# An operand ring of ten on ScalarE's queue, and a last stage without a barrier, in a hybrid decoder layer

### Which function is being tuned?

```python
xn = rms_norm(h, norm_g)
z = xn @ w_in                                   # 2048 -> 89 tiles of 128 columns
r, k, v, wd, ad = split(token_shift(z[:D_SHIFT]))
S, y = wkv7_scan(S0, r, decay(wd), k, v, ...)   # recurrence, in chunks of 64 tokens
ya = (group_norm(y) + bonus) * silu(g_r) @ w_proj_a
vn = layer_norm(vg)
yb = (u * chunk_spatial_mix(vn) * silu(g_g)) @ w_proj_b
m = sigmoid(gate_a) * ya + sigmoid(gate_b) * yb
out = rms_norm(h + m @ w_out, final_norm_g)
# further outputs: new recurrent states, new shift rows, vn of the sample
```

### Which lines change?

The ring has ten buffers in the middle stage: the four of before, and six tiles of the gating branch that are idle by then. The loads are asked for on ScalarE's queue: the first ten in the unit three before the renewing one, the other six during the renewing unit. The last stage is now a set of functions that each engine runs in the same block, right behind the middle stage. Its tiles lie in memory that the middle stage's tiles give back, except the buffers of its gates, which lie in `sgu_early`, the memory of the sample's states; SyncE asks for the first two pairs of gates as soon as those states are stored, then waits for all the stores. The first stage no longer waits for its stores at its end; GpSimd, ScalarE and VectorE wait for them at the start of the next block.

```diff
+RING = 10
 class Shared:
-        self.x_loaded = [sem(f"op_loaded{n}") for n in range(4)]
+        self.x_loaded = [sem(f"op_loaded{n}") for n in range(RING)]
+    def front_stored(self, engine):
+        for s in range(2):
+            engine.wait_ge(self.z_stored[s], 16 * ((NFRONT + 1 - s) // 2))
+    def ring_of(self, q):
+        return RING if q <= NPIECE else 4
+    def loads(self, q, k):
+        n = k % self.ring_of(q)
+        before = sum(len(range(n, KT, self.ring_of(p))) for p in range(1, q))
+        return before + k // self.ring_of(q) + 1
     def load_x(self, sp, q, k):
-        i, (at, w) = (q - 1) * KT + k, PIECES[q % NPIECE]
+        depth, (at, w) = self.ring_of(q), PIECES[q % NPIECE]
-        after(sp, self.x_ready, i - 3)
-        sp.dma_start(self.ring[k % 4][:, 0:w], src[:, at:at + w]).then_inc(self.x_loaded[k % 4], 16)
+        after(sp, self.x_ready, (q - 1) * KT + max(k - depth + 1, 0))
+        sp.dma_start(self.ring[k % depth][:, 0:w], src[:, at:at + w]).then_inc(self.x_loaded[k % depth], 16)
...
 # first stage, end of ScalarE's program
-                for s in range(2):
-                    act.wait_ge(stored[s], 16 * ((NFRONT + 1 - s) // 2))
...
 class Stream:
+    AHEAD = 3
+        sh.ring += [b[:, :] for b in (*self.vt, self.vsum, self.rs, self.mixed_sb, self.gate)]
-    def first_x(self, sp, q):
-        if q == NPIECE:
-            sp.wait_ge(self.y_stored, 16 * NHALF * (PW // CH))
+    def first_x(self, act, q, n):
+        if q == NPIECE and n == 0:
+            act.wait_ge(self.y_stored, 16 * NHALF * (PW // CH))
             for s in range(2):
-                sp.wait_ge(self.stored[s], 16 * self.stores(self.nt + s))
-        for k in range(4):
-            self.sh.load_x(sp, q, k)
+                act.wait_ge(self.stored[s], 16 * self.stores(self.nt + s))
+        if n == 0:
+            act.wait_ge(self.gated, q * self.G)
+        self.sh.load_x(act, q, n)
     def sync_slot(self, sp, j):
-            if self.renews(u) and k >= 4:
-                self.sh.load_x(sp, u // self.nt + 1, k)
             if k == KT - 1:
-                if self.renews(u + 1) and u + 1 < self.units:
-                    self.first_x(sp, (u + 1) // self.nt + 1)
                 self.sh.weights(sp, NFRONT + u + 4)
     def scalar_slot(self, act, j):
+            if self.renews(u + self.AHEAD) and k < RING:
+                self.first_x(act, u // self.nt + 1, k)
             if self.renews(u):
                 self.sh.x_high(act, u // self.nt + 1, k)
+                if 1 <= k <= KT - RING:
+                    self.sh.load_x(act, u // self.nt + 1, k + RING - 1)
...
 class Tail:
-        self.gate, self.part, self.mo = two("tl_gate", [P, 2, W]), two("tl_part", [P, 2, W]), two("tl_mo", [P, W])
+        self.gate = [free[:, 2 * W * s:2 * W * (s + 1)].rearrange("p (j c) -> p j c", j=2) for s in range(2)]
...
 # middle and last stage, one block
+        memory.close()
+        tl = Tail(nc, Scope(nc, stack), bank, gm.early)
             def _(sp):
                 all_slots(sp, sync_slot, gm.sync_slot)
-                sp.wait_ge(st_ready, S0)
-                for f in range(2):
-                    sp.dma_start(a["pwkv_out"][:, HP * f:HP * f + HP, :], st[f][:, :, :]).then_inc(state_stored, 16)
-                gm.sync_end(sp)
-                sp.wait_ge(state_stored, 64)
-                sp.wait_ge(y_stored, NSTEP * 16)
+                sp.wait_ge(state_stored[0], 32)
+                tail_gates(sp, 0)
+                tail_gates(sp, 1)
+                all_stored(sp)
+                tail_sync(sp)
             def _(pool):
+                sh.front_stored(pool)
                 all_slots(pool, pool_slot, gm.pool_slot)
+                tail_gpsimd(pool)
             def _(act):
+                sh.front_stored(act)
                 all_slots(act, scalar_slot, gm.scalar_slot)
+                tail_scalar(act)
             def _(dve):
+                sh.front_stored(dve)
                 all_slots(dve, vector_slot, gm.vector_slot)
+                all_stored(dve)
+                tail_vector(dve)
             def _(pe):
                 all_slots(pe, first_slots, gm.tensor_slot)
+                tail_tensor(pe)
```

More of the change, by code:

```diff
@@ L79, with __init__, kept @@
 class Scope:
-    def __init__(self, nc, stack):
-        self.nc, self.stack, self.sems = nc, stack, []
+    def __init__(self, nc, stack, memory=None):
+        self.nc, self.stack, self.memory, self.sems = nc, stack, memory or stack, []
         stack.callback(self.clear)
     def sb(self, name, shape, dt=F32):
+        return self.memory.enter_context(self.nc.sbuf_tensor(name, shape, dt))
+    def kept(self, name, shape, dt=F32):
         return self.stack.enter_context(self.nc.sbuf_tensor(name, shape, dt))
     def ps(self, name, shape):
-        return self.stack.enter_context(self.nc.psum_tensor(name, shape, F32))
+        return self.memory.enter_context(self.nc.psum_tensor(name, shape, F32))
     def sem(self, name):
@@ L117, in __init__ @@
         self.first_hi, self.first_lo = sem("first_hi"), sem("first_lo")
-        self.x_loaded = [sem(f"op_loaded{n}") for n in range(4)]
+        self.x_loaded = [sem(f"op_loaded{n}") for n in range(RING)]
         self.xh_ready, self.x_ready, self.x_used = sem("op_hi_ready"), sem("op_ready"), sem("op_used")
+        self.z_stored = [sem(f"z_stored{s}") for s in range(2)]
+    def front_stored(self, engine):
+        for s in range(2):
+            engine.wait_ge(self.z_stored[s], 16 * ((NFRONT + 1 - s) // 2))
     def weights(self, sp, n):
@@ L146, in low @@
         dve.tensor_tensor(self.wl[s][:, :], self.raw[s][:, :], self.wh[s][:, :].bitcast(F32), SUB).then_inc(self.lo_ready, 1)
+    def ring_of(self, q):
[4 more added lines that the diff above has]
+        return before + k // self.ring_of(q) + 1
     def load_x(self, sp, q, k):
-        i, (at, w) = (q - 1) * KT + k, PIECES[q % NPIECE]
+        depth, (at, w) = self.ring_of(q), PIECES[q % NPIECE]
         src = self.xT[k] if q < NPIECE else self.yT[k] if k < KH else self.sT[k - KH]
-        after(sp, self.x_ready, i - 3)
-        sp.dma_start(self.ring[k % 4][:, 0:w], src[:, at:at + w]).then_inc(self.x_loaded[k % 4], 16)
+        after(sp, self.x_ready, (q - 1) * KT + max(k - depth + 1, 0))
+        sp.dma_start(self.ring[k % depth][:, 0:w], src[:, at:at + w]).then_inc(self.x_loaded[k % depth], 16)
     def x_high(self, act, q, k):
-        i, w = (q - 1) * KT + k, slice(0, PIECES[q % NPIECE][1])
-        act.wait_ge(self.x_loaded[k % 4], 16 * (i // 4 + 1))
+        i, w, n = (q - 1) * KT + k, slice(0, PIECES[q % NPIECE][1]), k % self.ring_of(q)
+        act.wait_ge(self.x_loaded[n], 16 * self.loads(q, k))
         act.wait_ge(self.x_used, i + 1)
         if q < NPIECE:
-            self.nc.scalar.activation(self.xh[:, k, w], self.ring[k % 4][:, w], ACT.Copy,
+            self.nc.scalar.activation(self.xh[:, k, w], self.ring[n][:, w], ACT.Copy,
                                       scale=self.g_sb[:, k:k + 1]).then_inc(self.xh_ready, 1)
         else:
-            self.nc.scalar.activation(self.xh[:, k, w], self.ring[k % 4][:, w], ACT.Copy).then_inc(self.xh_ready, 1)
+            self.nc.scalar.activation(self.xh[:, k, w], self.ring[n][:, w], ACT.Copy).then_inc(self.xh_ready, 1)
     def x_low(self, dve, q, k):
-        i, w = (q - 1) * KT + k, slice(0, PIECES[q % NPIECE][1])
+        i, w, n = (q - 1) * KT + k, slice(0, PIECES[q % NPIECE][1]), k % self.ring_of(q)
         dve.wait_ge(self.xh_ready, i + 1)
@@ L171, in x_low @@
         if q < NPIECE:
-            dve.scalar_tensor_tensor(self.xl[:, k, w], self.ring[k % 4][:, w], self.g_sb[:, k:k + 1],
+            dve.scalar_tensor_tensor(self.xl[:, k, w], self.ring[n][:, w], self.g_sb[:, k:k + 1],
                                      self.xh[:, k, w].bitcast(F32), MUL, SUB).then_inc(self.x_ready, 1)
         else:
-            dve.tensor_tensor(self.xl[:, k, w], self.ring[k % 4][:, w], self.xh[:, k, w].bitcast(F32),
+            dve.tensor_tensor(self.xl[:, k, w], self.ring[n][:, w], self.xh[:, k, w].bitcast(F32),
                               SUB).then_inc(self.x_ready, 1)
@@ L213, in phase_front @@
         rt_ready, rstd_ready, xh_ready = sc.sem("fr_rt_ready"), sc.sem("fr_rstd_ready"), sc.sem("fr_xh_ready")
-        stored = [sc.sem(f"fr_stored{s}") for s in range(2)]
+        stored = sh.z_stored
         sh_ready, diff_ready, gs_ready = sc.sem("fr_sh_ready"), sc.sem("fr_diff_ready"), sc.sem("fr_gs_ready")
@@ L433, in __init__ @@
         two = lambda name, shape, dt=F32: [sc.sb(f"{name}{s}", shape, dt) for s in range(2)]
+        self.early = sc.kept("sgu_early", [P, G * W])
         self.stage = two("st_stage", [P, W])
@@ L439, in __init__ @@
         self.sig_ready, self.gate_ready, self.gated = sem("st_sig_ready"), sem("st_gate_ready"), sem("st_gated")
-        self.early, self.constants = sc.sb("sgu_early", [P, G * W]), sc.sb("sgu_constants", [P, 2 * G * Q])
```

(246 more changed lines are left out.)

194 lines of the change are left out of this document (removed).

### What does the profiler show before the change?

How to read it: one execution, slowest core, us unless ns; L and a number is a source line. 1 busy time by engine, 2 the same in 40 slices (tenths; PEclk the granted TensorE clock), 3 DMA queues, 4 the chain that set the end, 5 groups by cost and what they waited for, 6 DMA issues and landing times. The chain is left out here.

```text
span 3448.7 us, 61607 instructions
## 1 busy us (share of the span) xinstructions
PE 3337.6 (97%) x26008; PEld 3257.9 (94%) x26008; DVE 1737.0 (50%) x2316; ACT 1272.8 (37%) x1453; POOL 825.3 (24%) x1428
## 2 busy tenths in 40 slices
PE   8999999999999999999999989999986999999997
PEld 7999999998999999899999989999986999999997
DVE  7222222214656555666665556666533544555654
ACT  5000000112454444455544454655432333433432
POOL 0000000001343443344344335444500013003012
PEclk9999999999999999999999999999997999999999
DMA  5212112114443445544344444544534455554563
GB/s 186 76 61 75 64 68 75 61 71 129 133 134 119 131 141 143 153 128 139 116 134 141 141 141 139 154 145 135 170 120 148 169 174 171 184 198 164 202 204 132
DMA packets 325958, 463.01 MB, mean 134 GB/s; under 512 B 218546, under 2 KB 274354, under 8 KB 293940
## 3 DMA queue, kind: packets, MB, share of 16 engines
q1 hardware_dynamic: 315748, 433.68, 40.2%
q10 hardware_dynamic: 9936, 25.40, 1.9%
HBM read 395.21 MB, written 63.79 MB: 133 GB/s over the span
## 5 line engine op out<-in xcount | busy, mean ns | idle before, releaser
L141 ACT ACTIVATE w_hi<-w_raw 128x2048 fp32r<-128x2048 f32 x294 | 562.9, 1915 | 1531.8 <-PE fr_acc L386 665.2
L791 PE MATMUL st_acc<-x_hi,w_hi 128*128 128x384 f32 (+1 forms) x2688 | 914.1, 340 | 20.3 <-PEq L99 8.4
L791 PE MATMUL st_acc<-x_lo,w_hi 128*128 128x384 f32 (+1 forms) x2688 | 883.1, 329 | 0.0
L791 PE MATMUL st_acc<-x_hi,w_lo 128*128 128x384 f32 (+1 forms) x2688 | 882.6, 328 | 0.0
L146 DVE TENSOR_TENSOR w_lo<-w_raw,w_hi 128x2048 fp32r<-128x2048 f32 x295 | 688.5, 2334 | 327.5 <-ACT w_hi L141 327.4
L791 PEld LDWEIGHTS st_acc<-x_hi,w_hi 128*128 128x128 f32 x2688 | 511.3, 190 | 30.2 <-issue 10.9
L791 PEld LDWEIGHTS st_acc<-x_hi,w_lo 128*128 128x128 f32 x2688 | 511.4, 190 | 2.5
L791 PEld LDWEIGHTS st_acc<-x_lo,w_hi 128*128 128x128 f32 x2688 | 510.3, 190 | 0.0
L357 DVE TENSOR_TENSOR fr_stage<-fr_acc,rstd 128x768 f32<-128x768 f32 x31 | 29.7, 958 | 520.5 <-PE fr_acc L386 520.5
L1219 POOL TENSOR_TENSOR outer<-blocks 32x14 f32<-32x14 f32 (+6 forms) x476 | 178.1, 374 | 474.7 <-DMA blocks<-inv_a 440.0
L1962 PE MATMUL tl_acc<-x_hi,w_hi 128*128 128x384 f32 (+1 forms) x768 | 251.6, 328 | 28.2 <-PEq L99 26.8
(11 more groups left out here) (251 smaller groups left out, 5514.9 us busy)
## 6 DMA issues: line engine op xcount, KB each, us to landing
w_raw<-in_w_in SPq DMA_DIRECT2D x200, 1024.0 KB, 5.1
w_raw<-in_w_proj SPq DMA_DIRECT2D x48, 1024.0 KB, 4.9
w_raw<-in_w_out SPq DMA_DIRECT2D x48, 1024.0 KB, 4.9
z<-fr_stage ACTq DMA_DIRECT2D x33, 546.0 KB, 2.7
z<-st_stage SPq DMA_DIRECT2D x64, 192.0 KB, 5.5
tl_gate<-z SPq DMA_DIRECT2D x64, 192.0 KB, 2.5
zrk<-z SPq DMA_DIRECT2D x68, 128.0 KB, 5.3
tl_xr<-in_xT SPq DMA_DIRECT2D x32, 192.0 KB, 2.4
```

Source lines behind the costliest of these rows:

```text
L141: self.nc.scalar.activation(self.wh[s][:, :], self.raw[s][:, :], ACT.Copy).then_inc(self.hi_ready, 1)
L791: mm = pe.matmul(self.acc[s][:, w], wt[n][:, k * P:(k + 1) * P], x[:, k, w], start=(k == 0 and wt is sh.wh and x is sh.xh), stop=(k == KT ...
```

### How long did it take before?

| | before |
|---|---|
| median of 3 runs | 3454.22 us (3451.94 to 3457.16) |
| profiled execution | 3450.46 us, span 3448.7 us |
| TensorE matmul busy | 3337.6 us, 97% |
| VectorE busy | 1737.0 us, 50% |
| ScalarE busy | 1272.8 us, 37% |
| granted TensorE clock, mean | 0.985 |

### What happened to the run time?

Run time went down by 1.1%.

The kernel takes 3413.6 us (3411.6 to 3417.9, 4 runs) where it took 3453.4: a ratio of 0.9885, interval 0.9868 to 0.9902, some 40 us less. The forecast was 3423 us, 3414 to 3434.

The account below looks back on a forecast made before the run. The prediction took TensorE, busy 97% of the span, to bound the kernel. Its terms, 25.3 + 1.5 + 5 + 1.5 - 2.3 = 31 us, led from 3454 to 3423 us, between 3414 and 3434.

Parts of the forecast that it names:

- The border: Between middle and last stage: TensorE's standstill of 26.8 us shrinks to 1.5 us, so 25.3 us go.
- One reading: At the old border: operand halves ready only at 2650.8; from there to 2663.3 the core waits for stores and barrier.
- The renewals: Two earlier operand renewals: TensorE waits 5.3 us on operands and 4.8 us on weights; of these 10.1 us, 5 go.
- the wait for weights: At the two renewals: 4.8 us of TensorE waits on weights held up on SyncE's queue behind operand loads.
- The clock after the border: After the standstill nine matmuls took 3.0 us where eighteen fit; 1.5 us go if the short gap leaves the clock up.
- The first stage's stores: The wait for these stores no longer stands before the first stage's barrier: 1.5 us of the 8.4 go.
- New waits: Cost set against the gains, from late first gates and ScalarE issuing the operand loads: 2.3 us.
- The mechanism: SyncE asks for first gates after a late weight load; their sigmoids stand on ScalarE ahead of the third weight half.

### Why was the forecast right in direction and too small?

The main cause of the 40 us is twofold: the standstill of 27 us between the middle and the last stage is gone, and the two renewals of the operands cost 19 us less, because ten buffers filled ahead replace four. The start of the last stage and its end give some 9 us back. In two traces, 3448.7 us before and 3409.7 us after (the same changed kernel, traced a second time), it adds up: border 27.1 - 0.1 = 27.0; the four units around each renewal 52.5 - 43.1 and 54.4 - 45.1 = 18.7 together; the last stage's first three units 26.4 - 34.1 = -7.7; its end 18.8 - 20.2 = -1.4; that is 36.6 of 39.0 us, and the rest is spread over the first and middle stage.

- The border: right. I took 25.3 of 26.8 us off and kept 1.5 as a remaining gap; nothing remained. With the ring alone, behind the old barrier, 19.4 us of it stayed, so the ring by itself takes some 7 us off it and the common block the rest; with the border open but four buffers, TensorE waited 4.3 us there for operands and 4.3 for weight halves. One reading was loose: not all the time from the last operand half to the next product was stores and barrier, for until 2654.9 us ScalarE and VectorE made one more weight half.
- The renewals: this is the step that failed. I found 10.1 us of recorded waits and counted half of them, 5 us, with no row that said why half should stay; 18.7 us went. By the first trace after the change, where 19.1 went, it comes apart as follows. Of the 10.1 us, 7.1 went: the waits for operands fell from 5.3 to 0.5 us and those for weights from 4.8 to 2.5. So halving the row cost the forecast only 2 us, and the larger part of the miss is what I did not count. Waits put down to the recurrence fell by 4.5 us, 3.4 of them at one matmul:

```profile
PE bank L1467 <- DVE y L1458: 3.4, 1, 3.4
```

It waited for `y`, and VectorE made `y` right behind an operand half for which it had stood 5.9 us; that half's high part had waited as long on ScalarE for a load to land:

```profile
1421.96 1.20 DVE L172 SCALAR_TENSOR_TENSOR x_lo<-x_ring,norm_g_sb,x_hi 128x384 fp32r<-128x384 f32 x2 [5.86 <-ACT x_hi L161]
...
1423.28 0.42 DVE L1458 TENSOR_TENSOR y<-y,sd 128x256 f32<-128x256 f32 x1
```

The other 7.3 us are the clock. Each of the three longest of these stalls (3.4, 4.1 and 2.8 us) was followed by a stretch at the lower clock, here the windows during and after the first:

```profile
1420.00:1425.00 5.00, 1.57 (x14) 1.28 (x14) 2.57 (x7) 2.87 (x4) 4.15 (x12) 0.89 0.88 231
1425.00:1430.00 5.00, 5.00 (x71) 4.67 (x67) 2.30 (x5) 2.87 (x6) 0.07 (x1) 0.50 0.38 111
```

Over the units around the renewals the granted clock was 0.93 and 0.91 before and 1.00 after; beside 6.5 and 5.2 us of idle time that went, 3.0 and 4.3 us of busy time went with it. I had priced the clock at the border alone.

- What in the change does this is the depth, not the queue: with the ring of ten asked for on SyncE's queue the kernel took 3414.4 us and the units around the renewals 42.9 and 44.9 us; with four buffers on ScalarE's queue it took 3441.7, and they took 53.3 and 53.0. I had put the wait for weights down to SyncE's queue, blocked by operand loads; 2.5 of its 4.8 us stayed with the ring on either queue.
- The clock after the border: half right. The last stage's first products ran at full clock, as I said, but the clock fell twice within the next 25 us, behind waits of 2.7 and 3.0 us in the first trace and 2.7 us each in the second. The Trainium skill, TensorE: Matmul & The Clock Gate, Part 1, gives two levels, 1.2 and 2.4 GHz; the traces agree, 0.50 after the old border and 1.00 in an undisturbed stretch.
- The first stage's stores: 1.5 us forecast; the wait there went from 8.4 to 7.5 us, 0.9. The middle stage's first product came only 0.2 to 0.5 us sooner.
- New waits: 2.3 us forecast, 9.1 found (7.7 + 1.4), too small by a factor of four. The mechanism was the one named, late gates before the third weight half, but with a second wait of like size ahead of it, for the second weight half behind the sixteen operand halves, and the clock behind both. Asking for the gates at the start of the middle stage's last unit removed the one and not the other; it saved 2.5 us in the trace and nothing that could be measured in the time (3415.1 us, against 3413.6 with the change). The 1.4 us at the end (1.1 to 1.7 in all the traces with the open border) were not followed further.

In sum 25.3 (border) + 1.5 (clock) + 5 (renewals) + 1.5 (stores) - 2.3 (new waits) = 31 became 27.0 + 18.7 + 0.9 - 9.1 = 37.5 of the 39.0 us between the two traces, the clock's 1.5 being inside the last term. The renewals were forecast 13.7 us too small and the new waits 6.8 too small; the errors have opposite sign, so it is in part luck that the forecast missed by 9 us only.

### What carries over to other kernels?

Where a wait of the bounding engine goes away, count what hangs on it as well: the clock of the stretch behind it, and waits put down to other work that stands in order behind the same load. Do not halve a row without a second row that says what would keep the rest: here 7.1 of 10.1 us went, and most of what stayed was one wait of 2.5 us for a weight half, in every trace with ten buffers. An open border pays even where the next stage's operands are late, but less: the way from the last product of the middle stage to the fourth unit of the last one became 13.0 us shorter with four buffers and 19.3 with ten. So look for the loads, the weight halves and the gates of the next stage's first three units before counting the whole standstill as won.

### What did the runs show of the hardware that was not expected?

The first stage has two speeds, at the same granted clock and from execution to execution. In the window from 100 to 700 us of the change's second trace

```profile
100.00:700.00 600.00, 600.00 (x3651) 600.00 (x3650) 156.55 (x166) 52.36 (x29) 0.00 (x0) 1.00 0.19 69
```

and of the trace with the gates asked for earlier

```profile
100.00:700.00 600.00, 600.00 (x3602) 600.00 (x3601) 156.46 (x166) 52.39 (x29) 0.00 (x0) 1.00 0.19 68
```

TensorE is busy throughout, at PEclk 1.00, with the same program of the first stage, yet does 3651 and 3602 matmuls: 1.4%, so that the middle stage's first product starts at 810.3 us in the one and at 820.1 in the other. Three of eight traces, over all kernels run, show the slower one, with ten buffers and with four. The two traces from which the 39.0 us are added up both have the faster one, so it is no part of that gain. What sets it is open.
